# First layer of a two-block transformer kernel: two gate tiles computed inside the attention, the SSM output as a sum of four rotated parts on TensorE, sigmoids of the GLU in one batch

## The chip, the cores and the metric

One core of a Trainium2 chip. The metric is the device time of one launch in microseconds; the kernel before ran three times, with a median of 1717.23 us.

## What is computed

256 tokens of width 1024 pass through one hybrid block (the first layer) and then through two further layers, each with its mixture of experts (e1, e2, e3). Only the mixer of the first layer is touched:

```
h = rmsnorm(x)
q, k, v, f, u_ssm, g_attn, g_ssm = split(h @ w_in)     # 512, 512, 512, 8, 512, 1024, 1024
y_attn = forgetting_attention(rmsnorm(q), rmsnorm(k), v, f)       # 8 heads, causal
state  = complex linear scan over the tokens of B_bar u           # 32 groups x 64 states
y      = gelu(real(C state) + D u);  y_ssm = y * sigmoid(y @ w_glu)
mixed  = sigmoid(g_attn) * (y_attn @ w_proj_attn) + sigmoid(g_ssm) * (y_ssm @ w_proj_ssm)
x      = x + mixed @ w_out                                        # then the MoE e1
```

## The kernel before

All weights are fp32 and are read once. SP issues the weight loads in the order of the list `STREAM` (2 MB chunks) into ring slots 0, 1 and 2; a chunk's load waits until the last product of the chunk that holds the slot has been made (`load_chunk`, `last_use`), and SP is one queue, so a load that waits holds up all that stand behind it. After the stream come the expert weights of e1, e2, e3.

The order of work on each engine is written out by hand and joined by counters. `after(engine, who, name)` waits for a named milestone of another engine; `full`, `evacuated`, `open_bank`, `close_bank` and `read_out` hand PSUM banks over. An engine works strictly in its order, so whatever it waits for holds up everything behind.

The SSM part handles the 16 state tiles in four groups q = 0..3 of four tiles, and each group in two halves of 128 tokens.
- PE, `ssm_in(q)` (L1178): 8 products into banks 2 to 5 ("bu"). It needs these banks free, and DVE frees them in the second half of the group before (L2258).
- DVE, `ssm_states(q)`: per half it turns the input by the tabled powers (L2247 to L2249, then L2253 and L2255), scans four tiles twice (L2263), turns back (L2265 to L2271) and tells `ssm_state{2q+half}`. The first half ends with six small operations that carry the state over (L2276 to L2281). Before L2253 it waits for `ssm_y`, a counter that says that PE has read the same half of the group before.
- PE, `ssm_out(q)` (L1188): 8 products per half, from the buffer `ws`, to 32 rows of the bank each; the profile counts a product of fp32 as two MATMUL records.
- DVE, `ssm_skip(q)` (L2286): adds D u to the product y of the group; it stood between `ssm_states(q)` and `ssm_states(q + 1)`.

The eight gate tiles (`gate(n)`, L797, 16 products of 128x128 by 256 columns each) fill PE between these steps. ScalarE (ACT) applies the sigmoid to each (L1612) and later the GELU (L1618).

The attention works on 8 units (a pair of heads by half of the queries). In its loop, PE's iteration n makes the scores of unit n (L821, L827), then up to four steps of other work (`between`, two products per step, L860), then the value products of unit n - 2 (L838) and the transposes of the probabilities of unit n - 1 (L849), which wait for the softmax of DVE (L1798 to L1821) and ACT (L1471). `between` is the generator `glu_and_ssm`: four empty steps (iteration 0), the two tiles "glu" (iterations 1 and 2), twelve empty steps (iterations 3, 4 and 5), and the four tiles "ps" (iterations 6 to 9). After the attention come the tiles "pa" (L797 from 192.53 us) and the output product `residual` (L805), during which the memory tokens are turned (L785).

Of the kernel before, what the change touches and what calls it, by code (L numbers as in the profile page):

```python
# [22 lines left out]
ALU = mybir.AluOpType  # L23
# [27 lines left out]
SIGMOID_AT = 4  # L51
POOL_LEVELS = 4
# [31 lines left out]
STREAM = (["u", "q", "k", "v", "g0", "g1", "g2", "g3", "glu", "ps", "pa", "wo0", "wo1"],  # L84
# [13 lines left out]
def _build(ctx, nc, ins, out):  # L98
# [74 lines left out]
    PT_buf = sb("PT_buf", [P, 2, 2, T])  # L173
    P_buf = rows[:, :, :].rearrange("p a (b t) -> p (a b) t", b=4)
# [165 lines left out]
    for n in range(2 * NQ):  # L340
        use2("gate", n)
    plan_attention("at1", 8)
    use2("glu", 0)
    use2("glu", 1)
    for n in range(4):
        use2("ps", n)
# [154 lines left out]
    def normed(ln, e):  # L501
# [8 lines left out]
        "act": ["x_sq0", "x_rms0", "x_sq1", "x_rms1", "ssm_dt", "ssm_mag", "ssm_sin", "qk_rms", "f_ln", "x1_sq0", "x1_rms0", "x1_sq1", "x1_rms1", "e1_ge", "e1_p2", "x2_0", "x2_1"]  # L510
# [254 lines left out]
    def _(pe):  # L765
# [416 lines left out]
        def ssm_out(q):  # L1182
            b = open_bank(pe, "y", q)
            for half in range(2):
                after(pe, "vec", f"ssm_state{2 * q + half}")
                for c_ in range(2):
                    for jj in range(4):
                        last = mm(psum[32 * jj:32 * jj + 32, b, half * HALF_T:(half + 1) * HALF_T], c_cols[:, c_, 4 * q + jj, :],  # L1188
                                  ws[:, half, c_, jj, :], start=(c_ == 0), stop=(c_ == 1))
                last.then_inc(flag("ssm_y"), 1)  # L1190
            pe.wait_ge(flag("ssm_y"), 2 * q + 2)
            pe.sem_inc(bank_full[b], 1)
# [39 lines left out]
        close_bank(last, "F")  # L1232
        gate(0)
        gate(1)
        ssm_in(2)
        ssm_out(1)
        gate(2)
        gate(3)
        ssm_in(3)
        gate(4)  # L1240
        ssm_out(2)
        for n in range(5, 8):
            gate(n)
        ssm_out(3)

        def glu_and_ssm():

            for _ in range(4):
                yield
# [3 lines left out]
            for _ in range(4 * (SIGMOID_AT + 2) - 12):  # L1253
                yield
# [189 lines left out]
    def _(ac):  # L1444
# [169 lines left out]
        for n in range(8):  # L1614
            take_gate(n)
# [4 lines left out]
        def glu_gates():  # L1620

            for n in range(2):
                src = full(ac, "glu", n)
                read_out(act(y_ssm[:, 2 * n:2 * n + 2, :], src.rearrange("p (a t) -> p a t", a=2), ACT.Sigmoid), "glu", n)

        attention("at1", 8, ya, {SIGMOID_AT: glu_gates})

# [112 lines left out]
    def _(ve):  # L1740
# [496 lines left out]
        def ssm_states(q):  # L2237
# [6 lines left out]
            for half in range(2):  # L2244
# [20 lines left out]
                counted(tt(tmp, c_both, zs, ALU.mult))  # L2265
                n0 = counted(tt(w_[:, 0, :, :], s_t, zs[:, 1, :, :], ALU.mult))
                n1 = counted(tt(w_[:, 1, :, :], s_t, zs[:, 0, :, :], ALU.mult))
                ve.wait_ge(chain, n0)
                counted(tt(w_[:, 0, :, :], tmp[:, 0, :, :], w_[:, 0, :, :], ALU.subtract))
                ve.wait_ge(chain, n1)  # L2270
                step(tt(w_[:, 1, :, :], tmp[:, 1, :, :], w_[:, 1, :, :], ALU.add))  # L2271
                tell(f"ssm_state{2 * q + half}")
                if half == 0:
                    c1, s1 = e_pow(LEVELS, 0)[:, js], e_pow(LEVELS, 1)[:, js]
# [42 lines left out]
        ssm_skip(0)  # L2317
        ssm_states(1)
        ssm_skip(1)
        ssm_states(2)  # L2320
        ssm_skip(2)
        ssm_states(3)
        ssm_skip(3)
        evacuated(ve, "F")

        def ssm_gated():

            for n in range(2):
                evacuated(ve, "glu", n)
# [8 lines left out]
        for n in range(2 * NQ):  # L2338
# [7 lines left out]
        for n in range(4):  # L2346
            src = full(ve, "pa", n).rearrange("p (a t) -> p a t", a=2)
# [256 lines left out]
```

## Time and profile before

| | |
|---|---|
| median of three runs | 1717.23 us (1715.8 to 1717.59) |
| the profiled execution's own time | 1716.79 us |
| its span, first to last instruction | 1715.1 us |
| mean granted TensorE clock | 0.982 |
| TensorE busy | 1596.8 us, 93% |
| VectorE (DVE) busy | 526.4 us, 31% |
| ScalarE (ACT) busy | 266.0 us, 16% |
| HBM over the whole span | 332 GB/s |

The busy shares are means over stages of very different kinds. The first layer's mixer fills the first 240 us or so; from there on the experts' weights stream in at about 420 GB/s for most of the time. What this change touches lies between 41 us and 194 us. The rows give a start, then a duration, both in us, from the start of the span.

### The profile page before, as it was taken

To read this page: it belongs to the slowest core of one execution; us is meant where nothing else is said; L and a number is where in the kernel's file an instruction comes from. 1 tells how busy PE (TensorE), PEld (TensorE's weight loads), DVE (VectorE), ACT (ScalarE), POOL (GpSimd) and SP (SyncE) were. 2 spreads that over 40 slices of the span, in tenths; PEclk is the share of its full clock that TensorE was granted. 3 is DMA by queue.
4 is the path that set the end of the run, shared out by engine and by line. 5 is a ranking of instruction groups with operands and counts; after the bars stand their busy time and mean duration, and the time that the engine had idled before them with its cause. 6 is when DMAs were issued, how large, how long until landed. Compare 5 with 4: busy or idle time off the path is not lost.

```text
span 1715.1 us, 30624 instructions
## 1 busy us (share of the span) xinstructions
PE 1596.8 (93%) x12485; PEld 794.5 (46%) x12493; DVE 526.4 (31%) x1183; ACT 266.0 (16%) x526; POOL 28.7 (2%) x67
## 2 busy tenths in 40 slices
PE   7998998877799999999999999999899999999996
PEld 5486754543467543343433333674433434333332
DVE  7986343111047451111111111414531111111112
ACT  2304020000035221100100101214111100010010
POOL 4000000100000000000000000000000000000000
PEclk9999999998899999999999999999999999999999
DMA  6323559999984189999999999731399999999995
GB/s 248 148 99 147 209 203 413 422 421 421 423 337 161 59 324 422 421 422 422 422 422 422 422 422 424 318 147 50 147 354 422 422 422 422 422 422 422 422 422 230
DMA packets 79345, 570.21 MB, mean 332 GB/s; under 512 B 8864, under 2 KB 12336, under 8 KB 14384
## 3 DMA queue, kind: packets, MB, share of 16 engines
q1 hardware_dynamic: 77392, 563.23, 80.1%
q10 hardware_dynamic: 1888, 6.07, 0.9%
q8 instruction: 46, 0.75, 0.2%
q14 instruction: 19, 0.16, 0.0%
HBM read 568.22 MB, written 1.05 MB: 332 GB/s over the span
## 4 chain that ended last, share of the span: by engine, by line
PE 61%; DMA 31%; DVE 5%; issue 1%; SPq 1%; ACT 1%; DVEq 0%; ACTq 0%; PEldq 0%
DMA space<-in_e_up 30%; PE psum L1036 20%; PE psum L1075 8%; PE psum L860 5%; PE psum L797 4%; PE psum L805 4%; PE psum L1088 4%; PE psum L953 3%; PE psum L1393 1%; PE psum L1353 1%; PE psum L1162 1%; PE psum L940 1%; PE psum L849 1%; PE psum L1404 1%; PE psum L1293 1%
## 5 line engine op out<-in xcount | busy, mean ns | idle before, releaser
L1036 PE MATMUL psum<-space 128*32 (+1 forms) x5056 | 522.8, 565 | 54.3 <-DMA space<-in_e_up 48.6
L1036 PEld LDWEIGHTS psum<-space 128*32 128x32 f32 x5056 | 167.3, 113 | 395.8 <-issue 387.1
L1075 PE MATMUL psum<-space 128*32 128x512 f32 (+1 forms) x2304 | 255.5, 594 | 8.1 <-DMA space<-in_e_down 8.1
L2059 DVE TENSOR_TENSOR space<-space,psum 128x512 f32<-128x512 f32 (+1 forms) x40 | 25.4, 634 | 582.3 <-PE psum L1036 582.3
L1088 PE MATMUL psum<-space 128*128 128x512 f32 x320 | 150.3, 612 | 0.0
L1075 PEld LDWEIGHTS psum<-space 128*32 128x32 f32 x2304 | 71.9, 110 | 162.5 <-issue 162.5
L797 PE MATMUL psum<-xT,space 128*128 128x256 f32 x448 | 98.5, 380 | 3.0 <-ACT xT L1456 1.0
L1088 PEld LDWEIGHTS psum<-space 128*128 128x128 f32 x320 | 54.2, 189 | 96.6 <-issue 71.8
L2066 DVE COPY space<-psum 128x512 f32<-128x512 f32 x40 | 27.7, 692 | 231.7 <-PE psum L1075 231.7
L797 PEld LDWEIGHTS psum<-xT,space 128*128 128x128 f32 x448 | 84.6, 190 | 15.8 <-issue 4.6
L953 PE MATMUL psum<-space,xT 128*128 128x128 bf16 x1024 | 89.4, 219 | 0.0
L1524 ACT ACTIVATE space<-psum 128x512 f32<-128x512 f32 (+1 forms) x40 | 22.2, 554 | 416.8 <-PE psum L1036 416.7
L1490 ACT ACTIVATE space<-psum 128x512 f32<-128x512 f32 x43 | 25.7, 597 | 355.1 <-PE psum L953 267.0
L953 PEld LDWEIGHTS psum<-space,xT 128*128 128x128 bf16 x1024 | 68.0, 98 | 27.2 <-issue 26.8
L953 PE MATMUL psum<-space,PT_buf 128*128 128x128 bf16 x512 | 70.4, 219 | 0.0
L2018 DVE COPY space<-psum 128x512 f32<-128x512 f32 x43 | 29.7, 692 | 109.8 <-PE psum L953 78.4
L1530 ACT ACTIVATE space<-psum 128x512 f32<-128x512 f32 x40 | 23.9, 597 | 234.0 <-PE psum L1075 234.0
L860 PE MATMUL psum<-xT,space 128*128 128x256 f32 x256 | 59.2, 384 | 0.0
L860 PEld LDWEIGHTS psum<-xT,space 128*128 128x128 f32 x256 | 47.3, 190 | 9.1 <-issue 3.4
L805 PE MATMUL psum<-space,xT 128*128 128x512 f32 (+1 forms) x128 | 49.0, 541 | 0.2 <-PE psum L1188 0.2
L953 PEld LDWEIGHTS psum<-space,PT_buf 128*128 128x128 bf16 x512 | 39.3, 98 | 0.0
L940 PE MATMUL psum<-space 128*128 128x128 f32 x288 | 35.8, 278 | 0.2 <-DVE space L1997 0.2
(370 smaller groups left out, 1394.5 us busy)
## 6 DMA issues: line engine op xcount, KB each, us to landing
space<-in_e_up SPq DMA_DIRECT2D x160, 1024.0 KB, 20.2
space<-in_e_down SPq DMA_DIRECT2D x160, 1024.0 KB, 20.5
space<-in_e_gate SPq DMA_DIRECT2D x156, 1024.0 KB, 21.1
space<-in_stream SPq DMA_DIRECT2D x25, 2048.0 KB, 15.0
rows<-in_rows ACTq DMA_DIRECT2D x9, 512.0 KB, 6.3
rows<-in_e_gate SPq DMA_DIRECT2D x4, 1024.0 KB, 25.8
space<-in_stream SPq DMA_DIRECT2D x3, 1024.0 KB, 10.1
x_sb<-in_x SPq DMA_DIRECT2D x2, 512.0 KB, 4.3
```

The source lines that it names most:

```text
L797: last = mm(psum[:, b, n * T:(n + 1) * T], w[:, k, c * P:(c + 1) * P], rhs[:, k, :], start=(k == 0), stop=(k == K - 1))
L805: last = mm(psum[:, b, 0:c1 - c0], lhs[:, k0 + k, th * P:(th + 1) * P], w[:, k, c0:c1], start=(start and k == 0), stop=(stop and k == K - 1))
L860: last = mm(psum[:, b, n * T:(n + 1) * T], w[:, k, c * P:(c + 1) * P], rhs[:, k, :], start=(k == 0), stop=(k == K - 1))
L940: last = mm(psum[:, (4, 7)[half], k * P:(k + 1) * P], tok[:, th, (4 * half + k) * P:(4 * half + k + 1) * P], S[:, par, th, :], start=(th = ...
L953: last = mm(psum[:, (4, 7)[half], k * P:(k + 1) * P], parts[n][th][:, cols], S_half[:, par, th, :], start=(n == 0 and th == 0), stop=(n == ...
L1036: last = mm(psum[r, 5 + g, 0:FW], xg[:, u, k, r], w, start=(k == 0), stop=(k == KD - 1))
L1075: last = mm(psum[r, (4, 7)[half], :], hT[:, f, r], w, start=(f == 0), stop=(f == F - 1))
L1088: last = mm(psum[:, 2 * th + half, :], SwT[:, th * P:(th + 1) * P], og[:, half * 512:(half + 1) * 512], start=False, stop=False, skip_grou ...
L1490: act(xg[:, par, 0:4, :], psum[:, 4, :].rearrange("p (k c) -> p k c", k=4), ACT.Copy).then_inc(flag("moe_xgA"), 1)
L2018: ve.tensor_copy(xg[:, par, 4:8, :], psum[:, 7, :].rearrange("p (k c) -> p k c", k=4)).then_inc(flag("moe_xgB"), 1)
L2059: tt(hh[:, 0:FW], sg[:, 0:FW], psum[:, 6, 0:FW], ALU.mult).then_inc(flag("moe_h"), 1)
L2066: ve.tensor_copy(og[:, 512:1024], psum[:, 7, :]).then_inc(flag("moe_outB"), 1)
```

## The change

1. **Gates.** The early gate tiles are now 4, 5, 6, 7, 0, 1 in this order (`EARLY_GATES`), with the chunks g2, g3, g0, g1 in the same order in `STREAM`. Tiles 2 and 3 are made in the attention's steps (`late_gate`), in iterations 0 and 1, and 4 and 5; "glu" moves to iterations 2 and 3. The four empty steps of iteration 0 and the twelve of 3 to 5 are gone.
2. **State output.** DVE no longer adds the four rotated terms in pairs. It writes c zr and c zi into `rotated[half]` (in `rows` and `PT_buf`), and -s zi and s zr into `ws`; `ssm_out` adds all four as products, 16 per half instead of 8.
3. **Order.** `ssm_in(2)` stands ahead of the first gate, `ssm_in(3)` behind the second. `ssm_skip(q - 1)` runs in the middle of `ssm_states(q)`, behind its first half.
4. **Sigmoids.** In the attention ACT copies glu and the two late gates out of PSUM, and applies the sigmoid to both glu tiles at once and to gate 2 in one visit (iteration 4); gate 3 gets its sigmoid behind the attention, ahead of ACT's two loads (`gain`, `mem_tok`).

```
+EARLY_GATES = (4, 5, 6, 7, 0, 1)
...
-STREAM = (["u", "q", "k", "v", "g0", "g1", "g2", "g3", "glu", "ps", "pa", "wo0", "wo1"],
+STREAM = (["u", "q", "k", "v", "g2", "g3", "g0", "g1", "glu", "ps", "pa", "wo0", "wo1"],
...
+    rotated = [a.rearrange("p (c j t) -> p c j t", c=2, j=4) for a in
+               (rows[:, 1, :], PT_buf[:, :, :, :].rearrange("p a b t -> p (a b t)"))]
...
-                for c_ in range(2):
-                    for jj in range(4):
-                        last = mm(psum[32 * jj:32 * jj + 32, b, half * HALF_T:(half + 1) * HALF_T], c_cols[:, c_, 4 * q + jj, :],
-                                  ws[:, half, c_, jj, :], start=(c_ == 0), stop=(c_ == 1))
+                for n, src in enumerate((ws[:, half, :, :, :], rotated[half])):
+                    for c_ in range(2):
+                        for jj in range(4):
+                            last = mm(psum[32 * jj:32 * jj + 32, b, half * HALF_T:(half + 1) * HALF_T], c_cols[:, c_, 4 * q + jj, :],
+                                      src[:, c_, jj, :], start=(n == 0 and c_ == 0), stop=(n == 1 and c_ == 1))
...
+        ssm_in(2)
+        gate(4)
+        ssm_out(1)
+        gate(5)
+        ssm_in(3)
+        gate(6)
+        ssm_out(2)
+        gate(7)
         gate(0)
+        ssm_out(3)
         gate(1)
-        ssm_in(2)
-        ssm_out(1)
-        gate(2)
-        gate(3)
-        ssm_in(3)
-        gate(4)
-        ssm_out(2)
-        for n in range(5, 8):
-            gate(n)
-        ssm_out(3)
+
+        def late_gate(n):
+
+            yield from to_T_steps(chunk(pe, "g1", 512), (2 * (n % 2), 2 * (n % 2) + 1), ("gate", n), xT, KD, 2)
 
         def glu_and_ssm():
 
-            for _ in range(4):
-                yield
+            yield from late_gate(2)
             pe.wait_ge(flag("gelu"), NQ)
             for n in range(2):
                 yield from to_T_steps(chunk(pe, "glu", 512), (2 * n, 2 * n + 1), ("glu", n), yg, 4, 2)
-            for _ in range(4 * (SIGMOID_AT + 2) - 12):
-                yield
+            yield from late_gate(3)
...
+        def sigmoids():
+
+            glu(1)
+            evacuated(ac, "glu", 0)
+            evacuated(ac, "glu", 1)
+            step(act(y_ssm, y_ssm, ACT.Sigmoid))
+            finish(ac, "act", "glu_sigmoid")
+            evacuated(ac, "gate", 2)
+            step(act(gates[:, 4:6, :], gates[:, 4:6, :], ACT.Sigmoid))
+
+        attention("at1", 8, ya, {SIGMOID_AT - 2: lambda: late_gate(2), SIGMOID_AT - 1: lambda: glu(0), SIGMOID_AT: sigmoids,
+                                 SIGMOID_AT + 2: lambda: late_gate(3)})
+        evacuated(ac, "gate", 3)
+        step(act(gates[:, 6:8, :], gates[:, 6:8, :], ACT.Sigmoid))
+        finish(ac, "act", "gate3_sigmoid")
...
-                counted(tt(tmp, c_both, zs, ALU.mult))
-                n0 = counted(tt(w_[:, 0, :, :], s_t, zs[:, 1, :, :], ALU.mult))
-                n1 = counted(tt(w_[:, 1, :, :], s_t, zs[:, 0, :, :], ALU.mult))
-                ve.wait_ge(chain, n0)
-                counted(tt(w_[:, 0, :, :], tmp[:, 0, :, :], w_[:, 0, :, :], ALU.subtract))
-                ve.wait_ge(chain, n1)
-                step(tt(w_[:, 1, :, :], tmp[:, 1, :, :], w_[:, 1, :, :], ALU.add))
+                counted(stt(out=w_[:, 0, :, :], in0=zs[:, 1, :, :], scalar=-1.0, in1=s_t, op0=ALU.mult, op1=ALU.mult))
+                counted(tt(w_[:, 1, :, :], s_t, zs[:, 0, :, :], ALU.mult))
+                step(tt(rotated[half], c_both, zs, ALU.mult))
                 tell(f"ssm_state{2 * q + half}")
                 if half == 0:
+                    between()
...
-        ssm_skip(0)
-        ssm_states(1)
-        ssm_skip(1)
-        ssm_states(2)
-        ssm_skip(2)
-        ssm_states(3)
-        ssm_skip(3)
+        for q in range(1, NQ):
+            ssm_states(q, lambda: ssm_skip(q - 1))
+        ssm_skip(NQ - 1)
```

What PE has in a row behind the transpose of the cumulated log gates (L1231) up to the attention's first scores (L821), before; L797 is a gate, L1178 `ssm_in`, L1188 `ssm_out`:

```order
L1231 MATMUL psum<-ident,space 128x8 x2
L797 MATMUL psum<-xT,space 128x256 x32
L1178 MATMUL psum<-space 128x256 x8
L1188 MATMUL psum<-space 32x128 x16
L797 MATMUL psum<-xT,space 128x256 x32
L1178 MATMUL psum<-space 128x256 x8
L797 MATMUL psum<-xT,space 128x256 x16
L1188 MATMUL psum<-space 32x128 x16
L797 MATMUL psum<-xT,space 128x256 x48
L1188 MATMUL psum<-space 32x128 x16
L821 MATMUL psum<-space 128x128 x2
```

The same place of the changed kernel on PE, down to the second half of `ssm_out(2)`; L801 is now a gate, L1182 `ssm_in`, L1193 `ssm_out`:

```order
L1236 MATMUL psum<-ident,space 128x8 x2
L1182 MATMUL psum<-space 128x256 x8
L801 MATMUL psum<-xT,space 128x256 x16
L1193 MATMUL psum<-space 32x128 x8
L1193 MATMUL psum<-rows,space 32x128 x8
L1193 MATMUL psum<-space 32x128 x8
L1193 MATMUL psum<-PT_buf,space 32x128 x8
L801 MATMUL psum<-xT,space 128x256 x16
L1182 MATMUL psum<-space 128x256 x8
L801 MATMUL psum<-xT,space 128x256 x16
L1193 MATMUL psum<-space 32x128 x8
L1193 MATMUL psum<-rows,space 32x128 x8
```

`ssm_in(2)` now stands ahead of all gates, and one gate, not two or three, stands between each `ssm_in` and the `ssm_out` behind it.

On DVE, the end of a first half of a group and what follows it, before:

```order
L2265 TENSOR_TENSOR space<-space 128x1024
L2266 TENSOR_TENSOR space<-space 128x512
L2267 TENSOR_TENSOR space<-space 128x512
L2269 TENSOR_TENSOR space<-space 128x512
L2271 TENSOR_TENSOR space<-space 128x512
L2276 TENSOR_TENSOR ssm_s<-e_tab,space 128x4
```

And the same place in the changed kernel, group 1:

```order
L2289 SCALAR_TENSOR_TENSOR space<-space 128x512
L2290 TENSOR_TENSOR space<-space 128x512
L2291 TENSOR_TENSOR rows<-space 128x1024
L2307 SCALAR_TENSOR_TENSOR space<-space,vec,psum 128x256
L2297 TENSOR_TENSOR ssm_s<-e_tab,space 128x4
```

Two of the 512-column operations are gone, and `ssm_skip` (L2307) of the group before stands behind the first half.

## Rows read from the trace of the kernel before

**Rows 1.** The page, busy time of each engine with its share of the span

```profile
PE 1596.8 (93%) x12485; PEld 794.5 (46%) x12493; DVE 526.4 (31%) x1183; ACT 266.0 (16%) x526; POOL 28.7 (2%) x67
```

**Rows 2.** Timeline of PE, SSM stage; in brackets idle before and releaser

```profile
80.94 0.26 PE L1231 MATMUL psum<-ident,space 8*128 8x8 f32 x2
...
113.91 1.15 PE L1178 MATMUL psum<-space 32*128 32x256 f32 x16 [1.58 <-DVEq L2258]
114.98 7.17 PE L797 MATMUL psum<-xT,space 128*128 128x256 f32 x32
122.09 1.08 PE L1188 MATMUL psum<-space 128*32 128x128 f32 x32
...
146.31 0.64 PE L1188 MATMUL psum<-space 128*32 128x128 f32 x16 [1.28 <-DVEq L520]
147.64 0.49 PE L821 MATMUL psum<-space 64*128 64x128 f32 x4 [0.68 <-PE psum L1188]
```

**Rows 3.** Timeline of DVE, SSM stage

```profile
73.58 0.48 DVE L2286 SCALAR_TENSOR_TENSOR space<-space,vec,psum 128x256 f32<-128x256 f32 x1 [0.16 <-DVE nF L2315]
...
98.10 0.48 DVE L2286 SCALAR_TENSOR_TENSOR space<-space,vec,psum 128x256 f32<-128x256 f32 x1 [2.00 <-PEq L1192]
98.49 1.21 DVE L2247 TENSOR_TENSOR space<-space,psum 128x1024 f32<-128x1024 f32 x1
...
100.82 0.69 DVE L2253 TENSOR_TENSOR space<-space 128x512 f32<-128x512 f32 x1
...
112.11 0.68 DVE L2253 TENSOR_TENSOR space<-space 128x512 f32<-128x512 f32 x1
...
137.35 0.68 DVE L2253 TENSOR_TENSOR space<-space 128x512 f32<-128x512 f32 x1
...
145.52 0.68 DVE L2271 TENSOR_TENSOR space<-space 128x512 f32<-128x512 f32 x1
```

**Rows 4.** Timeline of PE in the attention and behind it

```profile
149.15 3.72 PE L860 MATMUL psum<-space 128*128 128x256 f32 x16
...
161.74 0.41 PE L849 MATMUL psum<-ident,rows 128*128 128x128 f32 x2 [1.74 <-DVE rows L1821]
...
164.72 1.09 PE L849 MATMUL psum<-ident,rows 128*128 128x128 f32 x4 [1.28 <-DVE rows L1821]
...
170.16 0.66 PE L849 MATMUL psum<-ident,rows 128*128 128x128 f32 x2 [1.05 <-DVE rows L1821]
...
171.90 4.75 PE L860 MATMUL psum<-space 128*128 128x256 f32 x16
...
192.53 14.05 PE L797 MATMUL psum<-space 128*128 128x256 f32 x64 [0.79 <-ACT space L1456]
```

**Rows 5.** Windows of PE: stretch, length, busy, granted clock, DMA share, GB/s

```profile
164.00:174.00 10.00, 8.06 (x35) 0.50 0.00 2
...
434.00:435.00 1.00, 1.00 (x16) 0.50 1.02 426
```

**Rows 6.** Timeline of PE in e1, each group of 64 products behind a wait

```profile
282.77 5.56 PE L1036 MATMUL psum<-space 128*32 128x256 f32 x64 [5.33 <-DMA space<-in_e_up]
...
342.32 3.66 PE L1036 MATMUL psum<-space 128*32 128x256 f32 x64 [1.79 <-DMA space<-in_e_up]
...
362.19 5.10 PE L1036 MATMUL psum<-space 128*32 128x256 f32 x64 [2.49 <-DMA space<-in_e_gate]
...
433.23 5.35 PE L1036 MATMUL psum<-space 128*32 128x256 f32 x64 [4.67 <-DMA space<-in_e_up]
```

**Rows 7.** Timeline of ACT, the load of a function table

```profile
148.07 1.28 ACT L1471 ACT_TABLE_LOAD   x1
```

**Rows 8.** Stream chunks, 60 to 186 us: count, KB, us to landing

```profile
space<-in_stream SPq DMA_DIRECT2D x6, 2048.0 KB, 7.7
```

**Rows 9.** The load of the memory tokens, issued by ACT (L1629) at 192.2 us

```profile
DMA to landing us min/median/max: 17.6/17.6/17.6
```

**Rows 10.** Timeline of PE, the turning of the memory tokens

```profile
213.28 1.91 PE L785 MATMUL psum<-ident,space 128*128 128x128 f32 x16
```

More of the change, by code:

```diff
@@ L339, in _build @@
     use2("F")
-    for n in range(2 * NQ):
+    for n in EARLY_GATES + (2,):
         use2("gate", n)
@@ L344, in _build @@
     use2("glu", 1)
+    use2("gate", 3)
     for n in range(4):
@@ L509, in _build @@
         + ["e3_sum", "ln32_var0", "x_final0", "ln32_var1", "x_final"],
[L510 removed]
+        "act": ["x_sq0", "x_rms0", "x_sq1", "x_rms1", "ssm_dt", "ssm_mag", "ssm_sin", "qk_rms", "f_ln", "glu_sigmoid", "gate3_sigmoid", "x1_sq0", "x1_rms0", "x1_sq1", "x1_rms1", "e1_ge", "e1_p2", "x2_0", "x2_1"]
         + [f"conv_gate{n}" for n in range(MT)] + ["conv_std", "ln21_std0", "ln21_std1", "e2_ge", "e2_p2", "e2_hi", "gain_T", "e2_mid0", "e2_mid1", "ln22_std0", "x3_0", "ln22_std1", "x3_1",
@@ L1612, in take_gate @@
             read_out(act(gates[:, 2 * n:2 * n + 2, :], src.rearrange("p (a t) -> p a t", a=2), ACT.Sigmoid), "gate", n)
-        for n in range(8):
+        for n in EARLY_GATES:
             take_gate(n)
@@ L1618, in _, with late_gate, glu @@
             act(yg[:, q, :], yg[:, q, :], ACT.Gelu_apprx_tanh).then_inc(flag("gelu"), 1)
[L1620 to L1626, printed above, removed]
+        def late_gate(n):
+            src = full(ac, "gate", n)
+            copy_out(("gate", n), gates[:, 2 * n:2 * n + 2, :], src.rearrange("p (a t) -> p a t", a=2))
+        def glu(n):
+            src = full(ac, "glu", n)
+            copy_out(("glu", n), y_ssm[:, 2 * n:2 * n + 2, :], src.rearrange("p (a t) -> p a t", a=2))
+        def sigmoids():
[11 more added lines that the diff above has]
+        finish(ac, "act", "gate3_sigmoid")
         ac.dma_start(gain, ins["rows"][0:1, :].partition_broadcast(P)).then_inc(flag("gain_loaded"), 16)
@@ L2235, in _, with ssm_states @@
         carry = ssm_s[:, 12:16, 0:4]
-        def ssm_states(q):
+        def ssm_states(q, between=lambda: None):
             js = slice(4 * q, 4 * q + 4)
@@ L2316, in _ @@
         tell("logf")
-        ssm_skip(0)
-        ssm_states(1)
-        ssm_skip(1)
-        ssm_states(2)
-        ssm_skip(2)
-        ssm_states(3)
-        ssm_skip(3)
+        for q in range(1, NQ):
+            ssm_states(q, lambda: ssm_skip(q - 1))
+        ssm_skip(NQ - 1)
         evacuated(ve, "F")
         def ssm_gated():
-            for n in range(2):
-                evacuated(ve, "glu", n)
+            after(ve, "act", "glu_sigmoid")
             step(tt(y_ssm, y_ssm, yg, ALU.mult))
@@ L2336, in take_ps @@
             read_out(tt(mixedT[:, 2 * n:2 * n + 2, :], src, gates[:, 8 + 2 * n:10 + 2 * n, :], ALU.mult), "ps", n)
-        for n in range(2 * NQ):
+        for n in EARLY_GATES:
             evacuated(ve, "gate", n)
@@ L2346, in _ @@
         for n in range(4):
+            if n == 2:
+                after(ve, "act", "gate3_sigmoid")
             src = full(ve, "pa", n).rearrange("p (a t) -> p a t", a=2)
```

## The prediction

> **What bounds the kernel now.** I read the page first: TensorE (PE) is busy 93% of the span, DVE 31%, ACT 16% [rows 1]. That says little here, because the change lies in one stage, so I then read the timelines of PE and DVE from 57 to 195 us. In the SSM stage PE and DVE take turns at holding each other up. PE waits 1.58 us for DVE to free the banks of `ssm_in(3)` (L2258) and 1.28 us for the last state half [rows 2]; DVE waits 2.00 us for the product that `ssm_skip(1)` reads [rows 3]. In the attention PE waits 1.74, 1.28 and 1.05 us for the softmax, and from 164 to 174 us it runs at a granted clock of 0.50, the lower of its two levels, 1.2 GHz [rows 4, 5]. So there is idle time to win in both stages. Behind the attention everything up to the product with `w_out` stands in PE's order, and the experts' loads start only when that product has let go of slots 0 to 2. A shift of the tiles "pa" (192.53 us, [rows 4]) therefore moves the end of the kernel by the same amount, as far as I can see. I need that shift.
>
> **The SSM stage, step by step.** The two operations taken from each half are of 128x512 elements, 0.68 us long [rows 3], and such operations follow each other at about 0.6 us, which takes 1.2 us from each half. The new SCALAR_TENSOR_TENSOR of 512 columns is not in the trace. Its bounds are one of 256 columns from PSUM, 0.48 us, and a plain 128x512 operation, 0.68 us [rows 3]; I take the second, since it has the same size. Group 0's two halves give 2.4 us, and so `ssm_states(1)` starts at 73.58 - 2.4 = 71.2 us (`ssm_skip(0)`, which was first at 73.58, now comes later).
>
> From there I follow the chain by distances between equal instructions:
> - start of a group to its first L2253: 98.49 to 100.82, 2.33 us. Group 1: 73.5 us.
> - first to second L2253 of a group: 100.82 to 112.11, 11.29 us; less 1.2, plus 0.39 for the skip that now stands between (98.10 to 98.49): 10.5 us. Group 1: 84.0 us [rows 3].
> - second L2253 to PE's next `ssm_in`: 112.11 to 113.91, 1.80 us [rows 2, 3]: 85.8 us.
>
> Here is the first catch. `ssm_in(2)` now stands ahead of the gates. PE gets there at 81.20 us plus 1.08 us for the doubled `ssm_out(0)` (8 products more, at the 1.08 us of 16 products [rows 2]), so at 82.3 us, and waits **3.5 us** with all gates queued behind. Before, the gates covered this.
>
> - PE then has `ssm_in` (1.07 us), a gate (7.11 us, both from the starts in [rows 2]), and the first half of `ssm_out` (16 products, 1.08 us), and DVE goes on 0.1 us later: 9.4 us in all. The next first L2253 is at 95.2 us. DVE alone would be there in 8.85 - 1.2 + 2.33 = 10.0 us from 84.0 (137.35 to the end at 146.20, and the head of a group, [rows 3]), so it waits 1.2 us for `ssm_y`.
>
> One group is thus 10.5 + 1.8 + 9.4 = 21.7 us, set by both engines in turn. Group 3's first L2253 is at 116.9 us, its second at 127.4, the last state half at 127.4 + 7.65 = 135.0 us. In group 2, PE comes out of gate(5) at 95.2 + 1.1 + 0.3 + 7.1 = 103.6 and gets `ssm_in(3)` at 107.5: a second wait, **3.9 us**. Behind the last state half come 1.1 us of products, a pause (between 0.3 and the 0.68 of [rows 2]; I take 0.5) and gate(1), 7.1 us. The attention begins at 143.7 us, where it began at 147.64: 3.9 us are won. Two gates, 14.2 us, have left the stage; the chain through DVE keeps the rest.
>
> **The attention.** It lasts 192.53 - 147.64 = 44.9 us before. Four units of four steps are added (iterations 0, 3, 4, 5), each 3.6 us (149.15 us, 8 products [rows 4]): +14.4. The waits of 1.74, 1.28 and 1.05 us go, with 0.4 us of small ones: -4.5. With PE filled, the stretch at the lower clock goes too: in it PE was busy 8.06 of 10 us at 0.50 [rows 5], which is half lost, -4.0; the unit of four steps at 171.90 us, 4.75 us against 3.72 though only its first part is slow, shows the size. Iteration 0 had nothing to hide, so its 3.6 us are pure cost. Sum: 50.8 us, and pa at 143.7 + 50.8 = 194.5 us, **2.0 us later** than before.
>
> ACT's added work stays hidden. In iteration 4 it has a copy, a table load of 1.28 us [rows 7], 1.0 and 0.6 us of sigmoid and a load back, some 5 us, and the probabilities that wait behind are wanted by PE only in iteration 5, over 7 us later. The sigmoid of gate 3, 1.9 us with its table, delays the load of the memory tokens to about 196.1 us; it took 17.6 us [rows 9] and is wanted 20.8 us behind the start of pa [rows 10], so about 1 us is left. The chunk of pa is loaded only after gate 3, some 18 us before its use, and wo0 behind it; a chunk takes 7.7 us to land [rows 8]. If that cover were gone, it would cost what is missing, 1 to 3 us.
>
> **The clock.** In e1, groups of 64 products behind a wait show what idle time does: 3.66 us behind 1.79 us of waiting, but 5.10, 5.35 and 5.56 us behind 2.49, 4.67 and 5.33 us, with a granted clock of 0.50 [rows 5, 6]. The waits of 3.5 and 3.9 us lie between. Each should cost about 1.45 us in the gate behind it, and that gate is in the chain: +2.9 us, bounds 0 and 3.8 (twice 1.90). By the Trainium skill (TensorE: Matmul & The Clock Gate, What's actually happening) the lower clock is the default and activity lifts it; by that rule gate(4) and gate(6) start slow, and the sum is 4.9 us; without it, 2.0. The rows agree with the rule.
>
> **Sum.** 1716.79 + 2.0 + 2.9 = 1721.7 us by the profiled run's own time. The median of the runs shown is 0.44 us higher; I say **1721.5 us**, 0.25% over it. What a measurement of this kernel can tell is about 0.2%, or 3.4 us: up to 1720.7.
>
> **Rivals.**
> 1. *The clock stays up at one or both waits.* For it: 1.79 us of waiting did not lower it, and PE is denser around these waits than in e1. Against it: 2.49 us did [rows 6]. 1718.8 to 1720.2 us, no difference. 0.28.
> 2. *DVE's chain is shorter than I add up, so the two waits of PE shrink and the change pays.* All of PE's new idle time is 3.5 + 3.9 us, and 1.9 us at the last half (gate(0) and the first half end at 133.1); without it and without the slow clock the end is at 1716.8 + 2.0 - 9.3 = 1709.5 us. It decides when each group's path through DVE is 2 us shorter than 10.5. Against it: equal operations take the same to 0.01 us in the rows. For it: work in this order has few stalls elsewhere. Faster, 1709.5 to 1713; 0.11.
> 3. *ACT or a load is late in or behind the attention* (the table loads of iteration 4, or the memory tokens that leave 1 us). For it: the margin of the tokens is thin, and their load shares the DMA engines with the experts' weights. 2 us more: 1723.7. 0.10. The Trainium skill (ScalarE: Activation LUTs, What ACT_TABLE_LOAD costs) adds a drain of about 1.4 us to each switch; by that estimate iteration 4 gets 2.8 us longer and is still covered, and the tokens' load would be 1.4 us later and late.
> 4. *The change nets out*, since the attention stays bound by its softmax in iterations 3 to 5 and PE's fill costs less than I add: 1717 us, 0.06.
>
> **The numbers.** Forecast 0.45 (own range 1719.8 to 1723.5), then 0.28, 0.11, 0.10 and 0.06. About a sixth of the forecast's own range lies under 1720.7. Slower by over 0.2%: 0.45 x 5/6 + 0.10 = 0.48; within: 0.40; faster: 0.12, with a little for what I missed. The range leaves out rival 2 and the far end of rival 3: 1716.2 to 1724.2 us.
>
> **What the changed profile would show.** DVE: two operations fewer per half, `ssm_state7` at about 135 us. PE: waits of 3 to 4 us at `ssm_in(2)` and `ssm_in(3)`, the granted clock at 0.50 behind each; attention from 144 or, with the clock, 147 us, with no wait over 0.5 us in iterations 0 to 6; pa at about 197.4 us. I am wrong if `ssm_in` finds its banks free, if the clock stays at 1.00 from 80 to 195 us, or if pa starts before 193 us.

## The result, and the profile after

The changed kernel takes **1724.34 us** (median of 20 runs, 1720.74 to 1729.91), the kernel before on the same occasion 1717.57 us (median of 20, 1714.92 to 1723.19). The ratio is 1.0043, 95% interval 1.0035 to 1.0051: slower by 0.4%. Forecast was 1721.5 us with a range up to 1724.2. The direction is right, the size is 2.8 us too small, and the median lies just above the range.

First the busy time of each engine on the page of the changed kernel, which answers to [rows 1]; its span is 1727.1 us:

```profile
PE 1602.6 (93%) x12613; PEld 799.5 (46%) x12621; DVE 516.7 (30%) x1167; ACT 269.4 (16%) x530; POOL 28.5 (2%) x67
```

DVE lost 9.7 us of work and PE gained 5.8 us. The share of PE is still 93%, so the page alone doesn't tell where the time went. The timelines of the stage do. PE (answers to [rows 2]; L1182 is `ssm_in`, L801 a gate, L1193 `ssm_out`, L825 the attention's scores):

```profile
79.50 0.26 PE L1236 MATMUL psum<-ident,space 8*128 8x8 f32 x2
85.75 2.09 PE L1182 MATMUL psum<-space 32*128 32x256 f32 x16 [6.00 <-DVEq L2282]
87.77 8.28 PE L801 MATMUL psum<-xT,space 128*128 128x256 f32 x32
...
109.42 1.15 PE L1182 MATMUL psum<-space 32*128 32x256 f32 x16 [3.97 <-DVEq L2282]
...
146.82 0.49 PE L825 MATMUL psum<-space 64*128 64x128 f32 x4
...
198.13 14.05 PE L801 MATMUL psum<-space 128*128 128x256 f32 x64 [0.79 <-ACT space L1462]
```

DVE in the same kernel (answers to [rows 3]; L2277 is the operation that waits for `ssm_y`):

```profile
71.14 1.22 DVE L2271 TENSOR_TENSOR space<-space,psum 128x1024 f32<-128x1024 f32 x1 [0.33 <-DVE nF L2336]
...
77.46 0.69 DVE L2289 SCALAR_TENSOR_TENSOR space<-space 128x512 f32<-128x512 f32 x1
...
83.96 0.68 DVE L2277 TENSOR_TENSOR space<-space 128x512 f32<-128x512 f32 x1
...
97.13 0.69 DVE L2277 TENSOR_TENSOR space<-space 128x512 f32<-128x512 f32 x1 [3.13 <-PE psum L1193]
...
120.43 0.69 DVE L2277 TENSOR_TENSOR space<-space 128x512 f32<-128x512 f32 x1 [2.76 <-PE psum L1193]
```

And windows of the changed kernel: all engines in the whole stage and in the attention, then behind the two waits of PE (stretch, length, busy time and count of PE, PEld, DVE, ACT and POOL, granted clock, DMA share, GB/s):

```profile
57.00:147.00 90.00, 76.65 (x559) 56.32 (x559) 69.95 (x137) 13.06 (x20) 0.00 (x0) 0.94 0.24 91
147.00:198.00 51.00, 50.34 (x296) 39.19 (x296) 18.68 (x53) 23.75 (x60) 0.00 (x0) 1.00 0.34 129
85.00:88.00 3.00, 2.25 (x17) 1.53 (x18) 2.57 (x8) 0.00 (x0) 0.00 (x0) 0.50 0.03 5
...
110.00:119.00 9.00, 9.00 (x44) 7.39 (x36) 7.31 (x13) 0.00 (x0) 0.00 (x0) 0.81 0.22 91
```

What the reader is to see: PE now stands twice in front of `ssm_in`, 6.00 and 3.97 us; the clock is at 0.50, the lower level of 1.2 GHz, from 85 to 88 us, around the end of the first wait; a gate of 7.1 us takes 8.28 there; and DVE pays for it, because its next group waits 3.13 us (1.2 were foreseen) for the `ssm_out` behind that slow gate. Behind the second wait `ssm_in(3)` still takes 1.15 us, and the gate behind it is the slow one. The attention begins at 146.82 us, only 0.8 us earlier than in [rows 2], though two gates of 14.2 us left the stage; it has no wait any more and lasts 51.3 us instead of 44.9. "pa" starts 5.6 us later than in [rows 4].

### The profile page after: what moved, and what is told of

The parts are those of the page before. It is cut to its first block, busy times and chain, and to the rows that moved or that the text cites. A ratio compares the mean times of both kernels' runs of the same rounds, so it can differ in the third digit from the quotient of the medians.

```text
span 1727.1 us, 30870 instructions
## 1 busy us (share of the span) xinstructions
PE 1602.6 (93%) x12613; PEld 799.5 (46%) x12621; DVE 516.7 (30%) x1167; ACT 269.4 (16%) x530; POOL 28.5 (2%) x67
## 4 chain that ended last, share of the span: by engine, by line
PE 56%; DMA 32%; DVE 8%; issue 2%; ACT 1%; SPq 1%; POOL 0%; DVEq 0%; ACTq 0%; POOLq 0%
DMA space<-in_e_up 27%; PE psum L1040 18%; PE psum L1079 8%; PE psum L864 5%; PE psum L801 5%; DMA space<-in_e_down 4%; PE psum L1092 4%; PE psum L957 3%; PE psum L809 2%; PE psum L1399 1%; PE psum L1359 1%; DVE space L2287 1%; PE psum L944 1%; PE psum L842 1%; PE psum L1410 1%
## 5 line engine op out<-in xcount | busy, mean ns | idle before, releaser
L801 PE MATMUL psum<-xT,space 128*128 128x256 f32 x384 | 87.7, 389 | 2.8 <-PE psum L1193 1.0
L801 PEld LDWEIGHTS psum<-xT,space 128*128 128x128 f32 x384 | 74.4, 195 | 15.5 <-issue 5.2
L864 PE MATMUL psum<-xT,space 128*128 128x256 f32 x320 | 74.1, 384 | 0.0
```

The lines of the kernel that those rows point to most:

```text
L801: last = mm(psum[:, b, n * T:(n + 1) * T], w[:, k, c * P:(c + 1) * P], rhs[:, k, :], start=(k == 0), stop=(k == K - 1))
L864: last = mm(psum[:, b, n * T:(n + 1) * T], w[:, k, c * P:(c + 1) * P], rhs[:, k, :], start=(k == 0), stop=(k == K - 1))
```

## The experiments

In all tables "pa" is the start of the tiles "pa" in the profiled execution, which closes the part that the change touches (192.53 us before, [rows 4]).

| kernel | attention starts | pa | median us (runs) | before, same chip | ratio, 95% interval |
|---|---|---|---|---|---|
| changed | 146.82 | 198.13 | 1724.34 (20) | 1717.57 | 1.0043, 1.0035 to 1.0051 |
| states_only | 147.18 | 193.37 | 1718.39 (11) | 1716.75 | 1.0012, 1.0001 to 1.0024 |
| late_only | 160.91 | 212.22 | 1739.62 (4) | 1716.75 | 1.0138, 1.0122 to 1.0154 |
| gate_ahead | 149.21 | 200.53 | 1726.49 (5) | 1716.75 | 1.0055, 1.0042 to 1.0069 |
| filled_waits | 143.90 | 195.22 | 1719.42 (11) | 1716.75 | 1.0010, 1.0000 to 1.0021 |
| halves6 | 133.99 | 186.94 | 1711.79 (8) | 1717.57 | 0.9967, 0.9951 to 0.9982 |
| halves7 | 139.59 | 183.76 | 1708.62 (9) | 1717.57 | 0.9951, 0.9935 to 0.9967 |
| after_again | 146.75 | 198.06 | 1725.47 (6) | 1717.57 | 1.0044, 1.0027 to 1.0061 |
| halves7_old_states | 155.34 | 199.95 | 1724.28 (11) | 1715.60 | 1.0047, 1.0033 to 1.0061 |
| halves7_filled | 139.53 | 183.70 | 1711.40 (11) | 1715.60 | 0.9962, 0.9946 to 0.9978 |
| halves7_mean | 139.58 | 183.75 | 1709.45 (8) | 1715.67 | 0.9966, 0.9956 to 0.9977 |
| halves7_again | 141.47 | 185.64 | 1711.04 (7) | 1715.67 | 0.9965, 0.9954 to 0.9976 |

The theory (A) was: what the change loses lies in the order of PE, in its two waits and in the clock that falls in them. The rivals were that DVE's chain alone sets the stage, that the gates in the attention cost more than they show, and that the loss comes later in the kernel.

**One part alone: the states.** The kernel before with rotated parts, doubled `ssm_out` and the skip between the halves:

```diff
+        for q in range(1, NQ):
+            ssm_states(q, lambda: ssm_skip(q - 1))
...
         gate(0)
         gate(1)
         ssm_in(2)
         ssm_out(1)
```

> The kernel before with the DVE part of the change alone: rotated state output, doubled ssm_out, ssm_skip between the halves; PE keeps its order and all eight gates stand ahead of the attention. Theory A (the stage is a race between PE's gates and DVE's chain): DVE gains 1.2 us per half, but PE gets 4.3 us more products, and ssm_in(2) stands behind two gates. ssm_state7 at about 138.4 us instead of 146.2, PE comes out of its gates at about 146, attention from about 148 us (before 147.64), total 1717 us, no change (+0.3 us). Theory B (DVE's chain alone sets the stage): the attention starts about 6 us earlier, 1711 us. If the odd wait at the end of e1 (3.5 us at the transposes of x2T) comes with PE's longer code, its scatter shows here too: runs up to 5 us above the lowest.

Theory A holds and theory B is excluded: the attention starts at 147.18 us, where about 148 had been worked out. The median is 1.6 us above the kernel before (0.2 to 4.1 us by the interval), where 0.3 was expected. The timeline of DVE in this kernel shows where the saved time went:

```profile
97.30 1.22 DVE L2250 TENSOR_TENSOR space<-space,psum 128x1024 f32<-128x1024 f32 x1 [6.20 <-PE psum L1180]
...
122.54 0.69 DVE L2256 TENSOR_TENSOR space<-space 128x512 f32<-128x512 f32 x1 [2.38 <-PE psum L1191]
...
146.69 0.48 DVE L2286 SCALAR_TENSOR_TENSOR space<-space,vec,psum 128x256 f32<-128x256 f32 x1 [6.34 <-PEq L1195]
```

DVE is done early and waits 6.20 us for `ssm_in(2)` and 6.34 us for the last products. PE has no wait of more than 0.65 us from its first gate at 81.89 us to the attention. With all eight gates in the stage, PE is the bound and DVE's gain is idle time.

**The other part alone: gates late, states as before.**

```diff
-                counted(stt(out=w_[:, 0, :, :], in0=zs[:, 1, :, :], scalar=-1.0, in1=s_t, op0=ALU.mult, op1=ALU.mult))
-                counted(tt(w_[:, 1, :, :], s_t, zs[:, 0, :, :], ALU.mult))
-                step(tt(rotated[half], c_both, zs, ALU.mult))
+                counted(tt(tmp, c_both, zs, ALU.mult))
+                n0 = counted(tt(w_[:, 0, :, :], s_t, zs[:, 1, :, :], ALU.mult))
...
```

> The changed kernel with the DVE part taken back: two gates in the attention, ssm_in ahead of the gates and the batched sigmoids stay, the states are made as before. Theory A: the chain through DVE keeps its 2.4 us per group, PE waits about 9.6 us at ssm_in(2) and as long at ssm_in(3), the clock falls behind both; last state half at 140 to 144 us, attention from 148.6 to 152.5 us, pa at 200 to 204 us, total 1725 to 1729 us. Theory B (the gates that leave the stage pay for themselves whatever DVE does): attention before 147 us, and total not above 1724 us.

1739.6 us, 11 to 15 us over what I expected, and the last state half at 151 us, not 140 to 144; the sign is that of theory A, the size is not. PE in this kernel:

```profile
89.00 2.09 PE L1180 MATMUL psum<-space 32*128 32x256 f32 x16 [8.86 <-DVEq L2279]
91.02 8.51 PE L799 MATMUL psum<-xT,space 128*128 128x256 f32 x32
...
116.51 2.09 PE L1180 MATMUL psum<-space 32*128 32x256 f32 x16 [8.49 <-DVEq L2279]
...
151.09 1.08 PE L1190 MATMUL psum<-space 128*32 128x128 f32 x16 [8.18 <-DVEq L522]
152.50 8.47 PE L799 MATMUL psum<-xT,space 128*128 128x256 f32 x32 [0.33 <-PE psum L1190]
```

Two waits were foreseen, a third of 8.18 us was not, nor the 4.99 and 4.89 us in which DVE waits in `ssm_skip` for an `ssm_out` that stands behind a slow gate. The two parts of the change don't add: one alone costs 0.8 us at pa, the other 19.7, both together 5.6.

**Gates one place ahead.**

```diff
-        ssm_in(2)
         gate(4)
-        ssm_out(1)
+        ssm_in(2)
         gate(5)
-        ssm_in(3)
+        ssm_out(1)
         gate(6)
...
```

> The changed kernel with each gate moved one place ahead: gate(4) before ssm_in(2), gate(5) before ssm_out(1), gate(6) before ssm_in(3) and so on. Theory A (the waits and the clock behind them are what the stage pays): PE has no wait at ssm_in(2) (it comes there at 86.9 us) and keeps a granted clock of 1.00 there; ssm_in(3) still waits 3 to 4 us. Attention 0.8 us earlier than in the changed kernel if the clock falls behind that second wait, 3 us earlier if it doesn't: 1721.3 to 1723.5 us. Rival (gates ahead hold back DVE's chain by as much): ssm_in(2) late by over 2 us, and 1724 us or more.

The first wait is gone and the clock stays up there, as theory A said, but "pa" is 2.4 us later than in the changed kernel, as the rival had it. In the medians the two can't be told apart (1.0055 and 1.0043, with overlapping intervals). PE:

```profile
87.45 1.15 PE L1182 MATMUL psum<-space 32*128 32x256 f32 x16
...
109.07 1.25 PE L1182 MATMUL psum<-space 32*128 32x256 f32 x16 [4.00 <-DVEq L2282]
...
137.95 1.08 PE L1193 MATMUL psum<-space 128*32 128x128 f32 x16 [8.62 <-DVEq L524]
...
140.21 9.07 PE L801 MATMUL psum<-xT,space 128*128 128x256 f32 x32 [0.33 <-PE psum L1193]
```

The 6.00 us came back as 8.62 us in front of the last half (1.70 us in the changed kernel), because the gate that had covered it was used up earlier, and DVE's chain had hardly moved (the last state half at 137.95 us instead of 138.33). The gate behind takes 9.07 us. So my theory needed a second half: a gate moved ahead helps only if DVE gets its operands earlier by it.

**The waits filled.** Products of zeros in front of `ssm_in(2)` and `ssm_in(3)`, order unchanged:

```diff
+        fill(7, 24)
         ssm_in(2)
...
+        fill(open_bank(pe, "gate", 6), 16)
         ssm_in(3)
```

> The changed kernel in its own order, with 24 and 16 products of zeros (128x512, bf16, into a bank that is not in use) in front of ssm_in(2) and ssm_in(3), which fill about 5 and 3.4 us of the two waits and compute nothing. Theory A (the clock falls in the waits and costs 2.1 and 1.8 us in what follows): ssm_in at the same times, 85.8 and then about 107.3 us, with a granted clock of 1.00 behind both, gates of 7.1 us, attention from 143 us, pa at 194.2 us, total 1720.4 us, 3.9 us below the changed kernel. Rival (the clock's cost lies off the path, the order is what costs): pa stays at 198 us and the total at 1724 us.

The timeline of PE in this kernel (L1243 is the filling):

```profile
81.50 5.13 PE L1243 MATMUL psum<-no_sum 128*128 128x512 bf16 x23 [0.16 <-issue]
86.56 1.15 PE L1182 MATMUL psum<-space 32*128 32x256 f32 x16
87.63 7.17 PE L801 MATMUL psum<-xT,space 128*128 128x256 f32 x32
...
104.22 3.40 PE L1243 MATMUL psum<-no_sum 128*128 128x512 bf16 x15
108.17 1.15 PE L1182 MATMUL psum<-space 32*128 32x256 f32 x16 [0.55 <-DVEq L2291]
109.25 7.17 PE L801 MATMUL psum<-xT,space 128*128 128x256 f32 x32
```

`ssm_in(2)` even starts 0.8 us later than in the changed kernel (PE came to this place 1.6 us later in this execution), and yet the attention starts 2.9 us earlier: the clock alone costs 2.9 + 0.8 = 3.7 us. The slow rows of the changed kernel give the same sum: 0.9 us in `ssm_in(2)`, 1.1 in the gate behind it, 1.7 in the gate behind the second wait. The attention lasts 51.3 us in both. The median is 2.7 us over the kernel before on its occasion, that of the changed kernel 6.8 us on its own: 4.1 us less, where theory A said 3.9. This is the direct measurement of the term "the clock" in my sum.

**Another order.** `ssm_out` by halves, and a gate in front of each operand that DVE still owes; every engine has the same instructions as in the changed kernel:

```diff
-        def ssm_out(q):
+        def ssm_out(q, half):
...
+        gate(4)
         ssm_in(2)
-        gate(4)
-        ssm_out(1)
+        ssm_out(1, 0)
         gate(5)
+        ssm_out(1, 1)
+        gate(6)
+        ssm_out(2, 0)
         ssm_in(3)
-        gate(6)
-        ssm_out(2)
         gate(7)
+        ssm_out(2, 1)
         gate(0)
-        ssm_out(3)
+        ssm_out(3, 0)
         gate(1)
+        ssm_out(3, 1)
```

> The changed kernel with the same instructions on every engine but another order on PE: ssm_out is called for one half at a time, and a gate stands ahead of each operand that DVE still owes (gate(4), ssm_in(2), ssm_out(1,0), gate(5), ssm_out(1,1), gate(6), ssm_out(2,0), ssm_in(3), gate(7), ssm_out(2,1), gate(0), ssm_out(3,0), gate(1), ssm_out(3,1)). Theory A (the change lost its time to waits of PE that the order makes, and to the clock behind them): DVE never waits for ssm_y, last state half at about 132.5 us, one wait of PE of 1.6 us ahead of the last products, granted clock 1.00 all through, attention from 134 us, 51.3 us long, pa at 185.4 us, total 1710 us, 7 us under the kernel before and 14 us under the changed one. Rival (the stage is bound by what both engines do in turn, whatever the order): attention not before 142 us and 1718 us or more.

The timeline of PE in this kernel, last half of `ssm_out` and start of the attention:

```profile
132.10 0.65 PE L1192 MATMUL psum<-space 128*32 128x128 f32 x16 [1.22 <-DVEq L524]
133.99 0.49 PE L825 MATMUL psum<-space 64*128 64x128 f32 x4 [0.81 <-PE psum L1192]
```

The attention starts at 133.99 us, 12.8 us before that of the changed kernel, with not one operation taken away; gate_ahead, with each `ssm_out` in one piece and gate(1) behind the last, starts it at 149.21 us. The attention is 52.9 us long and not 51.3: the window behind these two short waits is at a clock of 0.87:

```profile
134.00:147.00 13.00, 13.00 (x65) 0.87 0.26 110
```

**Seven gates ahead, one spread over three iterations.** The same halves, `gate(2)` back in front of `ssm_out(3, 1)`, iteration 0 empty:

```diff
-            yield from late_gate(2)
+            for _ in range(4):
+                yield
...
-            yield from late_gate(3)
+            for n, _ in enumerate(late_gate(3)):
+                yield
+                if n % 2:
+                    yield
```

> As the kernel with ssm_out by halves, but gate(2) goes back ahead of the attention (as the last tile in front of the last half of ssm_out), iteration 0 of the attention is empty again, and gate(3) is spread over iterations 3 to 5, two steps and a gap in turn. Theory A: no wait of PE from 80 us to the attention at 139.7 us; the attention is then 51.3 us less two units of 3.6 us, plus at most 1.5 us of waits that come back: 44.1 to 45.6 us, pa at 184 to 185.5 us, total 1708.5 to 1710 us: a gate in iteration 0 costs what it takes, here or there, and the two kernels differ by under 1.5 us. Rival (spreading leaves the waits for the softmax and the slow clock in iterations 3 to 5): attention of 48 us or more and 1713 us.

pa at 183.76 us, as worked out; the attention is 44.2 us long, and the windows of the stage and of the attention show no fall of the clock:

```profile
57.00:139.00 82.00, 80.03 (x589) 59.40 (x587) 69.27 (x136) 14.60 (x22) 0.00 (x0) 1.00 0.33 126
139.00:184.00 45.00, 43.53 (x265) 33.62 (x266) 19.07 (x54) 21.96 (x57) 0.00 (x0) 1.00 0.26 100
```

PE is busy 80.0 of 82 us where the changed kernel had 76.7 of 90. Between this kernel and halves6 pa differs by 3.2 us, where I allowed 1.5. About half of it, 1.6 us, is the attention of halves6 that the fall of the clock made longer; the other half fits the wait of 1.22 us at the last half, which the seventh gate now covers, so that it puts the attention off by 5.6 us and not by 7.1. In the medians the order of the two is not shown: the ratios are 0.9967 and 0.9951, with overlapping intervals.

**The same kernel with the old states** (the diff of late_only applied to it, with single products in `ssm_out`):

> The kernel with ssm_out by halves, seven gates ahead of the attention and gate(3) spread over iterations 3 to 5, but with the states made as in the kernel before: no rotated parts, single products in ssm_out, ssm_skip between the groups. Theory A (both parts are needed: the order takes away the waits, the shorter chain of DVE lets the seven gates fit): DVE's chain is 1.2 us longer per half and waits for y at each ssm_skip, last state half at about 143 us, PE waits 6 to 8 us over the stage, attention from 145 us (146.5 if the clock falls), pa at 189 to 191 us, total 1713 to 1716 us. Rival (the gain of that kernel comes from the order alone, the DVE part is idle): attention from 140 us and 1709 us.

1724.3 us, 8 to 11 us over my figure; the rival at 1709 us is excluded. DVE waits 4.45 and 4.59 us at `ssm_skip`, PE 2.51, 3.23, 4.17 and 3.23 us, with slow gates behind some, as the timeline of PE in this kernel shows:

```profile
89.03 1.15 PE L1180 MATMUL psum<-space 32*128 32x256 f32 x16 [2.51 <-DVEq L2286]
...
91.12 8.33 PE L799 MATMUL psum<-xT,space 128*128 128x256 f32 x32
...
110.73 1.08 PE L1189 MATMUL psum<-space 128*32 128x128 f32 x16 [3.23 <-DVEq L522]
115.99 2.09 PE L1180 MATMUL psum<-space 32*128 32x256 f32 x16 [4.17 <-DVEq L2286]
```

This order fits a DVE chain with the skip between the halves. With the skip between the groups, DVE stands in front of an `ssm_out` that the order puts behind a gate, and I had not counted that. So the states of the change are worth 16 us at pa in this order (183.76 against 199.95), and nothing in the order before.

**The changed kernel once more**, to see what of the loss behind pa is its own:

> The changed kernel once more, unaltered, for a second profile. Theory A (the 3.5 us in which PE waits for nothing shown at the transposes of x2T, and the slow clock there, are a chance event of that one execution): the transposes stand 288.2 us behind pa as in the kernel before, with a wait of 0.3 us, pa at 198 us again, span 1721 to 1724 us. Theory B (they belong to this program): the wait of about 3.5 us is there again, 291.5 us behind pa. Median 1724 us in either case.

Theory A, for this wait; the span of 1724.8 us is just above the 1721 to 1724 that it gave. In the first profile PE waits 3.47 us at the transposes of x2T (the tokens turned for the second layer) for nothing that the trace shows, and works at the lower clock behind; in the second it does not. The timeline of PE in the changed kernel's first execution:

```profile
489.61 3.49 PE L789 MATMUL psum<-ident,x_sb 128*128 128x128 f32 x16 [3.47 <-issue]
```

And in the repeated one:

```profile
486.60 1.94 PE L789 MATMUL psum<-ident,x_sb 128*128 128x128 f32 x16 [0.30 <-DVEq L524]
```

None of the other kernels shows the long wait, gate_ahead among them, which has the same number of instructions on PE (halves7 has 1.84 us there, released by DVE). The second profile has another loss in another place: `depthwise(4)` stands behind a wait of 1.97 us for DVE. The timeline of PE there, in the repeated execution:

```profile
557.52 8.80 PE L1299 MATMUL psum<-space 128*32 128x256 f32 x128 [1.97 <-DVE space L2444]
```

And in the first one:

```profile
562.09 7.11 PE L1299 MATMUL psum<-space 128*32 128x256 f32 x128 [1.97 <-DVE space L2444]
```

One wait, the same length, and once 1.7 us of lower clock behind it, once none. late_only (8.74 us) is the other of eleven profiles with this wait unfilled in which it fell.

**That wait filled, twice.** In halves7, products of zeros in front of `depthwise(4)`, first into its own bank, then into the free one of the second mean:

```diff
         close_bank(last, "head_mean")
+        fill(open_bank(pe, "depthwise", 4), 7)
         depthwise(4)
```

```diff
         close_bank(last, "head_mean")
+        fill(open_bank(pe, "mean"), 8)
         depthwise(4)
```

> The kernel with ssm_out by halves and seven gates ahead, with 7 products of zeros (128x512, bf16, nothing computed) in front of depthwise(4), in the wait of 1.97 us for DVE behind the first mean of the convolution. Theory A (the scatter of the runs comes in part from the clock, which falls behind this wait in some executions only: 2 of 9 profiles, 1.7 us each): depthwise(4) and (5) take 7.11 us, the median is 0 to 0.5 us lower, 1708.3 us, and the highest runs come down. Rival (the products delay depthwise(4), or DVE's part decides there): 0.5 us or more slower.

> As the kernel with seven gates ahead and halves, with 8 products of zeros behind the first mean of the convolution, this time into the bank of the second mean, which is free, so that they lie inside the wait of 1.97 us and not behind it (the earlier kernel put them behind the wait for the bank). Theory A (the clock falls behind this wait in some executions, and filling it keeps it up): depthwise(4) starts when it did without them, takes 7.11 us with depthwise(5), and the median is 0.2 to 0.6 us under that of the same kernel without the products, sent with it. Rival (this wait has no part in the scatter): same median within 0.2 us and the same scatter.

> The kernel with seven gates ahead and halves once more, unaltered, on the same chip as the kernel with the products in the mean's bank. Theory A: ratio to the kernel before 0.995 again, pa at 183.8 us, attention of 44.2 us, median 1708.6 us with runs up to 7 us above it. Rival (the first result owed part of its 9 us to chance): ratio above 0.997.

The first edit missed its aim: the wait is one for the bank, and the products landed behind it. The median of this kernel is 4.2 us under the kernel before. PE in halves7_filled (L1316 is the filling):

```profile
543.42 1.46 PE L1316 MATMUL psum<-no_sum 128*128 128x512 bf16 x6 [2.10 <-DVE space L2458]
544.81 7.11 PE L1308 MATMUL psum<-space 128*32 128x256 f32 x128
```

The second one put them inside the wait. PE in halves7_mean:

```profile
540.34 1.89 PE L1316 MATMUL psum<-no_sum 128*128 128x512 bf16 x8
542.47 7.11 PE L1308 MATMUL psum<-space 128*32 128x256 f32 x128 [0.24 <-DVE space L2458]
```

The median of halves7_mean is 1.6 us under that of halves7_again on the same chip, but the ratios, which go by all runs, are equal (0.9966 and 0.9965; the mean times are 1709.6 and 1709.7 us), and both kernels scatter by 4 to 5 us. That leaves open whether this wait matters to the median. The repeated halves7 came out at 0.9965 after 0.9951: 4.6 to 9.0 us under the kernel before. The two intervals overlap, and the second ratio lies between the 0.995 of theory A and the rival's "above 0.997"; the first result may owe a part to chance, which these two don't settle. In its profile PE comes to the first gate 1.9 us later (82.28 us against 80.34), and pa follows by as much (185.64 us against 183.76).

## Why the prediction was right in sign and short in size

- **DVE's chain.** `ssm_states(1)` at 71.14 us (said 71.2), first L2277 to second 10.49 us (10.5), `ssm_in(2)` at 85.75 (85.8). The new operation takes 0.69 us (0.68). (The doubled `ssm_out(0)` has 16 products more and not 8; 1.08 us is the price for 16, and the trace has 0.9.) Right to a tenth so far; over the whole stage the chain came out 0.6 us too long, since without the clock's 3.7 us the attention would have begun at 143.1 us and not at 143.7. Rival 2, which lived on this chain being 2 us shorter in each group, is excluded.
- **The waits.** They are where I put them. The first is 6.00 us and not 3.5, because PE came to this place at 79.8 us and not at 82.3; since DVE sets the end of this wait, that changed nothing on the path. The second is 3.97 us (said 3.9). Why PE was early stands far ahead of the stage. The timeline of PE in the profile before, its first products of w_in:

```profile
12.75 16.15 PE L1162 MATMUL psum<-xT,space 128*128 128x256 f32 x64 [1.42 <-DVE xT L1780]
```

  And in the changed kernel:

```profile
12.52 14.05 PE L1166 MATMUL psum<-xT,space 128*128 128x256 f32 x64 [1.42 <-DVE xT L1804]
```

  The same products took 2.1 us longer in the execution that I had added up from. They took 15.5 to 16.2 us in five of the thirteen profiles and 14.05 us in eight; the cause is open, since the granted clock is 1.00 there in both.
- **The clock: mechanism right, size too small.** I took 2 x 1.45 = 2.9 us, with 3.8 as the upper bound. Filling the waits gives 3.7 us. The 1.45 came from groups of 64 products in e1 [rows 6]. Here `ssm_in` itself ran slow too (2.09 us instead of 1.15), and it is in the path: 0.9 us behind the first wait on top of 1.1 us in the gate; behind the second the gate alone took 8.86 us, 1.7 more. Rival 1 (the clock stays up) is excluded in both profiles of this kernel. By the Trainium skill (TensorE: Matmul & The Clock Gate, What's actually happening) the throttled clock is the default and activity releases it; the low clock at both waits agrees with that, 0.50 from 85 to 88 us and 0.81 from 110 to 119 us.
- **The attention.** 51.3 us, said 50.8; no wait in it. pa is at +5.6 us, said +4.9 with the clock. This part of the sum is off by 0.7 us: the clock by +0.8, the attention by +0.5, the chain by -0.6.
- **ACT and the loads, rival 3.** The tokens' load is issued at 200.24 us, 8.0 us later than before (I had said 196.1, without the clock's share), took 17.0 us and is still hidden: their transposes start at 218.89 us without a wait. I had counted the margin at 1 us; it was 1.6. The table load took 1.28 us with the next activation at once behind it (197.79 and 199.09 us), so the drain of about 1.4 us that the Trainium skill adds to each switch of the table (ScalarE: Activation LUTs, What ACT_TABLE_LOAD costs) doesn't show here.
- **The step that failed.** It is the first one: "A shift of the tiles 'pa' [...] therefore moves the end of the kernel by the same amount, as far as I can see." The median of the kernel is 6.8 us later, 1.2 more than pa. The step took the pa and the end of one execution, 192.53 and 1716.79 us, for those of the kernel, and neither the part in front of pa nor the part behind it is the same in every execution.
  - *Behind pa.* Up to the transposes of x2T the shift does carry over: in the repeated profile they are 5.92 us later, pa 5.53. But the two profiles end 12.0 and 9.7 us later. What lies between are losses that come and go: 4.7 us at x2T in one, 1.7 us behind the convolution's wait in the other, and in e3 a wait for weights of 0.40 and 1.09 us that the profile before does not have at the same expert. From pa to the end of the span the thirteen profiles take 1521.6 to 1529.0 us, the kernel before 1522.6, near the lower end; the changed kernel 1529.0 and 1526.7. The profile before was one of few such losses, and I took it for the rule.
  - *In front of pa.* The profile before is one of the five with slow first products. halves7 and halves7_again show what that does where PE has no wait to take it up: 14.05 and 16.08 us for these products, pa at 183.76 and 185.64 us. In the kernel before, too, PE waits at most 0.60 us at a time from these products to its first gates, and DVE itself waits 2.00 us for PE at `ssm_skip(1)` [rows 3]. My estimate from these rows is that an execution of it without the slow start has its pa up to 2.0 us earlier; the changed kernel gains nothing, since its first wait ends when DVE is ready. The change would then cost up to 7.6 us at pa, and the 6.8 us of the medians lie between that and 5.6. This is worked out and not shown: there is one profile of the kernel before.

  With the 0.7 us in front of pa, the 1.2 us make 1.9 of the 2.8 us that the forecast lacked; the rest is the start of the sum, 1716.79 us where the later median of the kernel before is 1717.57, and 0.2 us that I took off at the end.

How the 1.2 us divide between the late start of the profile before, losses that belong to the changed kernel, and chance, is not settled. The kernels with a later pa lie 1 to 3 us above what pa alone gives (gate_ahead +8.0 at pa and +9.7 in the median, late_only +19.7 and +22.9, halves7_old_states +7.4 and +8.7), filled_waits does not (+2.7 and +2.7). The part behind pa does not grow with a later pa: it is 1526.0 us in late_only, 1522.6 in halves7_old_states, and 1525.5 in halves7, where pa is early. One cause for all of them was not found.

## What to carry to other kernels

Before gates, or any filler, are taken out of a stage where two engines wait for each other in turn, write down for each wait of the filled engine what covered it: here two gates of 7.1 us left and the stage became 0.8 us shorter. Here the change paid only with the order that belongs to it: one filler in front of each operand that the other engine owes, in pieces as fine as the waits, and the same instructions then ran 12.8 us shorter up to the attention. And price a wait on PE with what runs behind it at the lower clock, the small products at the head of the queue included; filling it with products of zeros both measures that price and, where the order can't be changed, wins it back.

## What was unexpected of the hardware

- The same wait of 1.97 us in front of `depthwise(4)` was followed by 7.11 us at full clock in nine of eleven profiles and by 8.74 and 8.80 us in two. In this program a wait of this length is no sure thing in either direction. It adds to the scatter of the profiles; whether it matters to the median is open (halves7_mean).
- Two short waits, 1.22 and 0.81 us with products between them, were followed by a mean clock of 0.87 over 13 us in the one profile of halves6, while 1.79 us in e1 had left it up [rows 6].
- PE stood 3.47 us in front of the transposes of x2T with nothing in the trace to wait for, in one of two profiles of the same kernel. The place is behind the branch over the overflow experts. Its cause is open; no run varied the branch.
- The first 32 products with w_in (64 records), behind a wait of 1.36 to 1.54 us, took 14.05 us in eight profiles and 15.5 to 16.2 us in five. Where PE is the bound, that moves all that follows by up to 2 us, and it is part of the scatter.
